# A recurrent mixer with one unpadded copy of its columns, grams over 64 rows, and plain transposes

### What does this kernel compute?

```python
def rwkv_step(S, inp):
    r_t, w_t, k_t, v_t, kk_t, a_t = inp
    sa = jnp.einsum('dbhij,dbhj->dbhi', S, -kk_t)
    S = (S * w_t[..., None, :] + sa[..., :, None] * (kk_t * a_t)[..., None, :]
         + v_t[..., :, None] * k_t[..., None, :])
    y = jnp.einsum('dbhij,dbhj->dbhi', S, r_t)
    return S, y

def rwkv7_bidirectional(p, ...):
    ...
    kk = heads(k * k_k)
    kk = kk * lax.rsqrt(jnp.sum(kk * kk, axis=-1, keepdims=True) + 1e-12)
    k_f = heads(k * (1.0 + (a_f - 1.0) * k_a))
    k_b = heads(k * (1.0 + (a_b - 1.0) * k_a))
    ...
    _, ys = lax.scan(rwkv_step, S0, xs)
    y_f = ys[:, 0].transpose(1, 0, 2, 3)
    y_b = jnp.flip(ys[:, 1].transpose(1, 0, 2, 3), axis=1)
    y = y_f + y_b
    ...
```

### What does the change do?

`Kz` loses its head axis, and each direction's columns are kept once, unpadded, in `TT[:, CN or CT, 0]` and `Kz[:, d]`: one plain `tensor_tensor` on VectorE takes the place of two `scalar_tensor_tensor` with a half mask. A gram contracts over its head's 64 partitions alone. `gram_n` issues its four matmuls as before; `gram_t` now takes both heads of a direction in one call and issues their matmuls in turns, after it has waited for both. Jobs 0, 1, 3 and 4 turn a chunk with one `transpose` instead of two products with half an identity.

```diff
-        Kz = ph.sb("Kz", [P, 2, 2, T])
+        Kz = ph.sb("Kz", [P, 2, T])
...
-        def Bz(d, e):
-            return flat(TT[:, (CN, CT)[d], e])
+        def B(d):
+            return flat(TT[:, (CN, CT)[d], 0])
...
-            def gram(out, left, right):
+            def gram(out, left, right, e):
                 for n in range(NT):
                     c0 = slice(n * P, (n + 1) * P)
-                    ins = pe.matmul(out[:, c0], left[:, c0], right[:, c0], start=True, stop=True)
+                    ins = pe.matmul(out[:, c0], left[hd(e), c0], right[hd(e), c0], start=True, stop=True)
                 return ins
...
-                gram(bank[(g % 2, 7, 1 - g % 2, g % 2)[m]], Bz(d, e), ft[:, g % 2, d, A_]).then_inc(s.gr_n, 1)
+                gram(bank[(g % 2, 7, 1 - g % 2, g % 2)[m]], B(d), ft[:, g % 2, d, A_], e).then_inc(s.gr_n, 1)

             def gram_t(g, m):
-                e, d, kind = m % 2, m // 2 % 2, m // 4
-                if m >= 4:
-                    pe.wait_ge(s.gm, 12 * g + m - 3)
-                    pe.wait_ge(s.kz, 2 * g + d + 1)
-                elif m == 0 and g == 0:
-                    pe.wait_ge(s.af, 8)
+
+                d, kind = m // 2 % 2, m // 4
+                for e in range(2):
+                    if m >= 4:
+                        pe.wait_ge(s.gm, 12 * g + m + e - 3)
+                        pe.wait_ge(s.kz, 2 * g + d + 1)
+                    elif m == 0 and g == 0:
+                        pe.wait_ge(s.af, 8)
                 if kind != 1:
                     pe.wait_ge(s.rf, 2 * g + d + 1)
-                gram(bank[2 + m % 4], Kz[:, d, e] if kind else Bz(d, e), ft[:, g % 2, d, A_ if kind == 1 else R_]).then_inc(s.gr, 1)
+                left, right = Kz[:, d] if kind else B(d), ft[:, g % 2, d, A_ if kind == 1 else R_]
+                for n in range(NT):
+                    c0 = slice(n * P, (n + 1) * P)
+                    for e in range(2):
+                        ins = pe.matmul(bank[2 + (m + e) % 4][:, c0], left[hd(e), c0], right[hd(e), c0], start=True, stop=True)
+                        if n == NT - 1:
+                            ins.then_inc(s.gr, 1)
...
+                    src = B(d) if t < 2 else Kz[:, d]
                     for n in range(NT):
-                        for e in range(2):
-                            src = (Bz(d, e) if t < 2 else Kz[:, d, e])[:, n * P:(n + 1) * P]
-                            ins = pe.matmul(b[:, n * P + HR * e:n * P + HR * e + HR], src, G.c("ident", HR * e, HR * e + HR), start=True, stop=True)
+                        ins = pe.transpose(b[:, n * P:(n + 1) * P], src[:, n * P:(n + 1) * P], G.c("ident"))
...
-                for e in range(2):
-                    ins = dve.scalar_tensor_tensor(Bz(d, e), af[:, d, g, :], half[e], Kz[:, d, 0], ALU.mult, ALU.mult)
-                ins.then_inc(s.bz, 1)
+                dve.tensor_tensor(B(d), af[:, d, g, :], Kz[:, d], ALU.mult).then_inc(s.bz, 1)
...
-                    for e in (1, 0):
-                        ins = dve.scalar_tensor_tensor(Kz[:, d, e], kd[:, d, :], half[e], Kz[:, d, 0], ALU.mult, ALU.mult)
-                    ins.then_inc(s.kz, 1)
+                    dve.tensor_tensor(Kz[:, d], kd[:, d, :], Kz[:, d], ALU.mult).then_inc(s.kz, 1)
```

More of the change, by code:

```diff
@@ L3140, in rwkv_phase @@
         A_, R_ = range(2)
-        half = (G.c("blk64", 0, 1), G.c("blk64", P - 1, P))
         incl, strict = (G.c("le"), G.c("ge")), (G.c("lt"), G.c("gt"))
@@ L3599, in _ @@
                 if g is not None:
-                    for m in range(4):
-                        gram_t(g, m)
+                    gram_t(g, 0)
+                    gram_t(g, 2)
                 if g is None:
@@ L3613, in _ @@
                     gram_t(g, 4)
-                    gram_t(g, 5)
                     job(g, 3)
                     gram_t(g, 6)
-                    gram_t(g, 7)
                     job(g, 4)
@@ L3627, in _ @@
                     gram_t(g, 8)
-                    gram_t(g, 9)
                     job(g, 6)
@@ L3634, in _ @@
                     gram_t(g, 10)
-                    gram_t(g, 11)
                     values(g, 0)
@@ L3663, in decays @@
                     act.activation(ft[:, b, d, R_], bank[7][:, :], ACT.Exp)
-                    act.activation(Kz[:, d, 0], bank[7][:, :], ACT.Exp, scale=-1.0).then_inc(s.ex, 1)
+                    act.activation(Kz[:, d], bank[7][:, :], ACT.Exp, scale=-1.0).then_inc(s.ex, 1)
                 else:
```

### What did one profiled run look like?

How to read it: one execution, slowest core, us unless ns; L and a number is a source line. 1 busy time by engine, 2 the same in 40 slices (tenths; PEclk the granted TensorE clock), 3 DMA queues, 4 the chain that set the end, 5 groups by cost and what they waited for, 6 DMA issues and landing times. The chain is left out here.

```text
span 2479.9 us, 30354 instructions
## 1 busy us (share of the span) xinstructions
PE 2220.9 (90%) x11597; PEld 1722.9 (69%) x11597; DVE 1017.9 (41%) x1686; ACT 788.7 (32%) x1237; POOL 881.5 (36%) x788
## 2 busy tenths in 40 slices
PE   7999897999987988999996988789999898599994
PEld 5888776777776876888875655678888687444441
DVE  3222355676753463332245554465674215311112
ACT  4333242443433434333324444222121423111110
POOL 4333146565652444444321102335444343000001
PEclk9999899999998999999997999899999999699998
DMA  5433032333323433323305302111111333799994
GB/s 163 108 77 87 11 101 73 89 93 80 88 52 97 130 128 119 101 90 96 118 17 104 80 29 82 29 30 29 23 31 22 101 91 130 297 409 423 423 423 168
DMA packets 287448, 300.30 MB, mean 121 GB/s; under 512 B 78192, under 2 KB 248432, under 8 KB 277680
## 3 DMA queue, kind: packets, MB, share of 16 engines
q1 hardware_dynamic: 278584, 266.80, 34.1%
q0 software_dynamic: 5280, 19.18, 2.1%
q10 hardware_dynamic: 3456, 12.58, 1.2%
HBM read 322.01 MB, written 26.84 MB: 141 GB/s over the span
## 5 line engine op out<-in xcount | busy, mean ns | idle before, releaser
L2607 PE MATMUL moe_bank<-ex_wgu,Y 128*64 128x512 f32 x768 | 171.0, 596 | 1.6 <-ACT Y L2654 1.6
L655 PE MATMUL gdn_bank<-hh,gdn_ws 128*128 128x512 f32 x368 | 161.1, 438 | 9.3 <-POOL gdn_ws L885 9.3
L885 POOL TENSOR_TENSOR gdn_ws<-gdn_wr,gdn_ws 128x1024 fp32r<-128x1024 f32 x44 | 105.7, 2408 | 117.4 <-ACT gdn_ws L1179 117.3
L657 PE MATMUL gdn_bank<-hh,gdn_ws 128*128 128x512 f32 x368 | 145.9, 397 | 0.0
L656 PE MATMUL gdn_bank<-hl,gdn_ws 128*128 128x512 f32 x368 | 145.3, 395 | 0.0
L2607 PEld LDWEIGHTS moe_bank<-ex_wgu,Y 128*64 128x64 f32 x768 | 66.2, 138 | 100.9 <-issue 100.9
L2579 POOL DMA_INDIRECT hT<-token_rows,rows x24 | 22.8, 951 | 304.1 <-PE moe_bank L2592 236.5
L2285 DVE TENSOR_TENSOR ff_hes<-hT,ff_hes 128x1024 fp32r<-128x1024 f32 x16 | 23.5, 1469 | 207.5 <-ACT ff_hes L2244 207.5
L655 PE MATMUL ff_bank<-ff_wds,ff_hes 128*128 128x512 f32 x256 | 99.7, 389 | 1.8 <-DVE Y L2301 1.8
L656 PE MATMUL ff_bank<-ff_wds,ff_hes 128*128 128x512 f32 x256 | 99.6, 389 | 0.0
L657 PE MATMUL ff_bank<-ff_wds,ff_hes 128*128 128x512 f32 x256 | 99.6, 389 | 0.0
(11 more groups left out here) (590 smaller groups left out, 6008.8 us busy)
## 6 DMA issues: line engine op xcount, KB each, us to landing
ex_wgu<-in_w_gate_e SPq DMA_DIRECT2D x48, 1024.0 KB, 19.1
ex_wgu<-in_w_up_e SPq DMA_DIRECT2D x48, 1024.0 KB, 18.5
ex_wd<-in_w_down_e SPq DMA_DIRECT2D x48, 1024.0 KB, 21.3
Y<-in_w_in SPq DMA_DIRECT2D x48, 512.0 KB, 3.9
gdn_wr<-in_w_in SPq DMA_DIRECT2D x44, 512.0 KB, 4.2
wu<-in_w_ff SPq DMA_DIRECT2D x16, 1024.0 KB, 11.7
ff_wd<-in_w_ff SPq DMA_DIRECT2D x16, 1024.0 KB
expert_rows<-Y ACTq DMA_DIRECT2D x24, 512.0 KB
```

The lines of the kernel that those rows point to most:

```text
L655: pe.matmul(bank, left(0, l), right(0, r), start=(start and n == 0), stop=False)
L657: ins = pe.matmul(bank, left(1, l), right(0, r), start=False, stop=(stop and n == len(pairs) - 1))
L885: pool.tensor_tensor(ws[:, r % 2, 1], raw[r], ws[:, r % 2, 0], ALU.subtract).then_inc(s.lo, 1)
L2607: ins = pe.matmul(bank[2 + j][half, :], hgT[:, j, k, half], w[:, e, k], start=(k == 0), stop=(k == KT - 1))
```

### How fast was the old version?

| | |
|---|---|
| median of 3 runs | 2488.51 us (2475.11 to 2491.18) |
| profiled execution | 2481.65 us, its span 2479.9 us |
| TensorE matmul busy | 2220.9 us, 90% |
| TensorE weight load busy | 1722.9 us, 69% |
| VectorE busy | 1017.9 us, 41% |
| GpSimd busy | 881.5 us, 36% |
| ScalarE busy | 788.7 us, 32% |
| granted TensorE clock, mean of the core | 0.953 |

### What did the forecast say?

Each period was taken as bound by the loop through memory and GpSimd's solve, meeting TensorE's own end, so TensorE savings there hardly counted. Removing the 11.6 us column waits took 11 us off 2488.5, to about 2478 us, range 2462 to 2491.

### Faster or slower?

| | before | after |
|---|---|---|
| median | 2487.36 us (2475.11 to 2491.18, 7 runs) | 2499.16 us (2494.40 to 2502.86, 7 runs) |
| profiled execution, its span | 2481.65 us, 2479.9 us | 2498.64 us, 2496.8 us |
| TensorE matmul busy | 2220.9 us | 2213.8 us |
| VectorE busy | 1017.9 us | 1006.5 us |
| granted TensorE clock, mean | 0.953 | 0.940 |

It has 192 fewer matmul instructions, TensorE and VectorE are busy for less time, and its TensorE clock is lower.

A forecast was written before the change was run, and what follows sets the result against it.

The forecast's parts named there:

- the sum: Whole kernel: 11 us off for the column waits in the recurrent mixer, from 2488.5 to about 2478 us.
- the saved TensorE time is held back by the transfer and the solve: Recurrent mixer, paired periods: TensorE savings, at most 45 us over four periods, nearly all become idle time before the inverses.
- One plain product in their place takes these waits away, 11.6 us.: Ahead of the masked blocks: one VectorE operation replacing two (3.50 us) removes TensorE's 7 waits for padded columns, 11.6 us.
- and little more, since the products behind them keep their length.: Behind the column waits: TensorE's products take as long as before, so little is gained beyond 11.6 us.
- my rivals: Lower clock after idling, 21 us more (2510 us); or TensorE the later end in most periods, up to 45 us off.
- the rival with the low clock behind the wait: After four inverse returns, about 16 us run longer by half: 21 us more, 2510 us; slower by over 1% given 0.06.

### Why was the prediction wrong?

**The outcome.** I forecast 11 us faster (2478 us, 2462 to 2491), with a chance of 0.79 for within 1% and 0.06 for slower by over 1%. Measured was 2499.16 us against 2487.36 us, 0.6% slower. That this is within 1% is luck: a smaller gain than forecast and two losses that the sum did not have. The main cause is TensorE's clock, by two ways, each changed alone in an experiment. First, the initial grams of a period over 64 rows instead of 128: that edit alone, made to the kernel before, took it from 2485.25 to 2507.90 us (ratio 1.0073, 1.0042 to 1.0105), with the clock at 1.2 GHz for about 20 us in each of three periods. Second, the time that TensorE saved became a wait of 38.1 us for the inverses in four returns, behind which it ran at 1.2 GHz: with that wait filled by products nobody reads, the changed kernel went from 2499.16 to 2493.92 us, from a ratio of 1.0060 (1.0046 to 1.0075) to 1.0030 (1.0016 to 1.0045).

**Right: the saved TensorE time is held back by the transfer and the solve.** The prediction had four jobs (a chunk turned into row form by products, now by transposes) saving 1.30 us each a period (measured 1.90 to 0.66 us, so 1.24) and six pairs of the grams behind the first ones at most 1.00 us each (2.00 to 1.16 us, so 0.84), 5.0 + 5.0 = 10 us a period, and expected nearly all of it to be idle time. TensorE's wait for the inverses rose from 5.6 to 38.1 us. The section from `nadd`, the GpSimd additions just ahead of its solve, to the return of the inverses took 28.8 to 29.5 us before and 29.2 to 29.6 us after: TensorE's savings did not shorten it.

**Wrong: "One plain product in their place takes these waits away, 11.6 us."** TensorE's waits for the columns that VectorE makes fell from 11.6 to 5.7 us in 7, half of what I took off. To take them away whole, the one operation would have had to end 1.6 to 1.8 us sooner than the two (3.50 us) did. In the changed kernel's timeline, VectorE and GpSimd, the one operation that is left takes 2.83 us:

```profile
1747.21 2.44 POOL L3257 TENSOR_TENSOR rw_ws<-rw_wr,rw_ws 128x1024 fp32r<-128x1024 f32 x1 [1.77 <-ACT rw_ws L3651]
1747.36 2.83 DVE L3836 TENSOR_TENSOR rw_TT<-oaT,rw_Kz 128x512 f32<-128x512 f32 x1
...
1751.96 0.69 DVE L3836 TENSOR_TENSOR rw_TT<-oaT,rw_Kz 128x512 f32<-128x512 f32 x1
```

The same operation takes 0.69 us a little later. The first begins 0.15 us behind the start of a GpSimd operation of 2.44 us and ends 0.54 us behind its end, so most of its time is that operation's. Two operations in a row paid this once: 3.50 us for two, 2.83 us for one, 0.67 us less and not half. For the second direction, with no GpSimd operation beside it, two took 1.41 us and one 0.69 us: 0.72 us less. The Trainium skill, "SBUF — State Buffer", section "SBUF: two separate sides", says that a VectorE operation with two SBUF inputs and a GpSimd operation that reads SBUF share one pair of ports as an exclusive lock for a whole instruction; the trace agrees, with 2.83 us beside 0.69 us.

**Wrong, and the largest step: "and little more, since the products behind them keep their length."** The first grams over 64 rows did keep their length, 1.13 us for four matmuls, when the clock was at 2.4 GHz. But the clock fell behind them: from the first gram to `nadd` the three periods took 49.35 us before and 59.22 us after, 9.9 us more, the largest single part of the 16.9 us between the two spans. This path stood in neither my sum nor my rivals. It did not turn the sign alone: with either of the two losses taken away the kernel was still slower than before (ratios 1.0034 and 1.0030). Putting the first grams back over 128 padded rows (with the padding on VectorE and two of the four turning jobs) brought the changed kernel from 2499.16 to 2495.07 us, though it gave VectorE's saving back. The falls in the middle of the periods were there also with the wait for the inverses filled, so they don't come from that wait.

**Mis-sized: the rival with the low clock behind the wait.** It was priced at 8 us a period, half again on 16 us. The clock was low for about 4.5 to 6.5 us behind each return (1798.5 to 1805 us in one), the sixteen instructions there took 3.78 instead of 2.05 us, and with the wait filled the way from return to first gram was 2.4 and 2.8 us shorter in the last two periods. Filling the wait gave back 5 us in all (6 us with the first grams over 128 rows), not 32. The mechanism was right and the size five to six times too large; it stood as a rival with a small chance, where a loss of 5 to 6 us belonged in the sum. The Trainium skill, "TensorE: Matmul & The Clock Gate", section "HAM oscillation — how this bites in real kernels", describes a TensorE that waits for a transfer and returns at half clock each time; the trace agrees, with 3.78 us beside 2.05 us for the same sixteen instructions.

**What stays open.** It is open why the fall in the middle lasts about 20 us in the kernel before with that one edit, but 7, 7 and 17 us in the changed kernel (7, 17 and 7 us with its wait filled), which has four transposes where the other has eight products, shorter gram pairs and shorter VectorE operations. What the transposes do to the clock was not tried alone; in the first two periods of the changed kernel they come behind the fall (1766.48 us, the clock being back at 1760.5 us), so they did not begin it. The VectorE saving was never measured with the clock held, since both kernels with the first grams over 128 rows have the two longer operations back. And with both causes taken away the kernel still took 2488.86 us against 2485.25 us (ratio 1.0019, 1.0009 to 1.0028).

### What carries over to other kernels?

Before counting a faster engine as gain, look for what ends at the same time: where TensorE and a transfer meet, its saving turns into idle time, and idle time can cost clock behind it. In a stretch where TensorE is already part idle, work that looks wasted (zero rows in a padded product) may be what holds its clock; use the smaller product where it shortens a dense stretch (the gram pairs in turns, 2.00 to 1.16 us), and leave it where it shortens nothing (the first grams, 1.13 us either way). And an operation that was measured in a group held up by another engine isn't worth its share of the group (0.67 us here, of 3.50 us for two).

### What did the hardware show that I had not expected?

Alone, a product over 64 of 128 rows took as long here as one over all rows (1.13 us for four), but it didn't hold the clock in the same way. In the kernel before with only that changed, the clock fell within 2 us of the first such gram's start in each of three periods (from 1662.16 to 1663.5 us in the first), behind equal waits and equal instruction counts, where with 128 rows it fell in one period of three. Over all six traces the clock fell in the middle of all nine periods with the first grams over 64 rows (for 6.8 to 20.5 us) and of four in nine with 128 rows (for 3.4 to 6.8 us). What in the engine makes the difference isn't shown. In the mixer's first period the same is seen in the timelines of TensorE. In the kernel before, the clock was back at 2.4 GHz by the second of the four first grams:

```profile
1573.18 1.78 PE L3420 MATMUL rw_bank<-hT,rw_TT 128*128 128x128 f32 x8
...
1576.35 2.92 PE L3420 MATMUL rw_bank<-hT,rw_TT 128*128 128x128 f32 x24 [1.39 <-DVE rw_TT L3835]
```

In the changed kernel the same 24 instructions over 64 rows, with a shorter wait ahead of them, ran at 1.2 GHz throughout, and the clock came back only at 1589.5 us (before: 1574.5 us, with a second fall from 1585 to 1588 us). In sum it was low for about 27 us in this period in all three kernels with 64 rows, and for 17, 17 and 10 us in the three with 128:

```profile
1574.37 2.07 PE L3419 MATMUL rw_bank<-hT,rw_TT 64*128 64x128 f32 x8
...
1576.68 4.77 PE L3419 MATMUL rw_bank<-hT,rw_TT 64*128 64x128 f32 x24 [0.24 <-DVE rw_TT L3836]
```

Two products on different row halves in turns do run side by side: sixteen instructions took 1.16 us against 2.00 us. So do their weight loads, 0.97 us after against 1.87 us before:

```profile
1774.92 0.97 PEld L3451 LDWEIGHTS rw_bank<-hT,rw_Kz 64*128 64x128 f32 x16 [0.17 <-issue]
1774.87 1.87 PEld L3420 LDWEIGHTS rw_bank<-hT,rw_Kz 128*128 128x128 f32 x16
```
